# A causal depthwise convolution on TensorE: eight phases, 16 channels and five shifts in place of four phases, 32 channels and nine shifts

### What is the reference?

```python
def conformer_conv(val_b, gate_b, conv_w, conv_b, ln_g, ln_b):
    g = val_b * jax.nn.sigmoid(gate_b)
    c = lax.conv_general_dilated(g, conv_w[:, None, :], window_strides=(1,),
        padding=[(CONV_W - 1, 0)], dimension_numbers=('NWC', 'WIO', 'NWC'),
        feature_group_count=D_B)                 # depthwise, width 31, 512 channels
    c = c + conv_b
    c = layer_norm(c.reshape(bsz, seq, H_B, HD_B), ...)   # 4 groups of 128 channels
    return jax.nn.silu(c).reshape(bsz, seq, D_B)

for l in range(2):
    h = rms_norm(x, norm1_g[l])
    u_a, v_a, val_b, gate_b = split(h @ w_in[l])
    mix = concat([spatial_gating(u_a, v_a, ...), conformer_conv(val_b, gate_b, ...)])
    x = x + mix @ w_out[l]
    x = x + square(relu(rms_norm(x, norm2_g[l]) @ w_ff1[l])) @ w_ff2[l]
return rms_norm(x, final_g)
```

### Which lines change?

The number of phases `PH` becomes 8. The partitions then hold 16 channels times eight phases, a group is eight parts of 128 columns, and the width of 31 needs five shifts. Shifts 0 to 3 fill the ring slot, shift 4 stays in `TP8`. `TP8` now holds one layer's matrices instead of both layers', so it is saved to DRAM once and loaded anew for each layer step. The bfloat16 taps of one layer at a time are kept in `TAPS`. Everything laid out by phase follows: the order of positions within a chunk, the evacuation of the convolution (`conv_evac`), its SiLU and its variance are loops over `PH`. The input parameters of the spatial gate are staged in `VN` instead of `F`.

```diff
-PH = 4
+PH = 8
 NM = TB // PH
 NQ = (KW - 1 + PH - 1) // PH + 1
...
-    tapd = nc.dram_tensor("tapd", [8, 128, 4096], BF16, kind="Internal").ap()
+    tapd = nc.dram_tensor("tapd", [10, 128, 4096], BF16, kind="Internal").ap()
...
-    TAPS = sb("TAPS", [128, 2 * NA, NS], BF16)
+    TAPS = sb("TAPS", [128, NA, NS], BF16)
...
-        r0 = lg * PH
-        steps = [partial(P.op, "dve", spread_mul(TP8[:, r0:r0 + PH, :], TAPS[:, r0:r0 + PH, QS * PH:NS], PH),
-                         reads=[("TAPS", lg // 4), "MASK"], writes=[("TP8", lg // 4, lg % 4)])]
+        r0 = (lg % 4) * PH
+        steps = []
...
+    def save_last():
+        P.op("sp", lambda: nc.sync.dma_start(out=tapd[8], in_=tp8f), reads=tp8k, writes=[("TAPD", 8)], dma="tl")
+
+    def load_last(l):
+        P.op("sp", lambda: nc.sync.dma_start(out=tp8f, in_=tapd[8 + l]), reads=[("TAPD", 8 + l)], writes=tp8k, dma="tl")
...
-                lhs = tapf[:, (a * QS + q) * 128:(a * QS + q + 1) * 128] if q < QS else TP8[:, (l * 4 + gi) * PH + a, :]
+                lhs = tapf[:, (a * QS + q) * 128:(a * QS + q + 1) * 128] if q < QS else TP8[:, gi * PH + a, :]
...
+        if i + 1 < len(layer_steps):
+            load_last((l + 1) % n_layers)
         q = 3
```

More of the change, by code:

```diff
@@ L38 @@
 T_WS, T_BIAS, T_TAP = 0, 1024, 2048
+NF = 2 * NA * NS
 TH = NA * NS
@@ L355, in tap_steps, with last_step @@
             taps = TAPS[:, r0 + a, 0:QS * PH].rearrange("p (q j) -> p q j", j=PH)
-            steps.append(partial(P.op, "dve", spread_mul(out, taps, QS),
-                                 reads=[("TAPS", lg // 4), "MASK"], writes=keys))
-        return steps
+            steps.append(partial(P.op, "dve", spread_mul(out, taps, QS), reads=["TAPS", "MASK"], writes=keys))
+        return steps
+    def last_step(gi, out, keys):
+        r0 = gi * PH
+        shape = [128, PH, CH, PH]
+        return partial(P.op, "dve", partial(
+            nc.vector.tensor_tensor, out=out[:, r0:r0 + PH, :].rearrange("p q (c j) -> p q c j", j=PH),
+            in0=TAPS[:, r0:r0 + PH, QS * PH:NS].unsqueeze(2).to_broadcast(shape),
+            in1=MASK[:].unsqueeze(1).unsqueeze(3).to_broadcast(shape), op=ALU.mult),
+            reads=["TAPS", "MASK"], writes=keys)
     def stage_taps():
@@ L363, in stage_taps @@
         steps = []
[L364 to L367, removed]
-        return steps
+        for k in range(5):
+            if k < 4:
+                steps += tap_steps(4 + k, flat, keys)
+            else:
+                steps += [last_step(gi, flat.rearrange("p (r c) -> p r c", c=128), keys) for gi in range(4)]
+            lg = 4 + k if k < 4 else 9
+            steps.append(partial(P.op, "sp", partial(nc.sync.dma_start, out=tapd[lg], in_=flat),
+                                 reads=keys, writes=[("TAPD", lg)], dma="tg"))
+        return steps
+    tp8k = [("TP8", gi) for gi in range(4)]
+    tp8f = TP8[:].rearrange("p a b -> p (a b)")
+    def save_last():
+        P.op("sp", lambda: nc.sync.dma_start(out=tapd[8], in_=tp8f), reads=tp8k, writes=[("TAPD", 8)], dma="tl")
+    def load_last(l):
+        P.op("sp", lambda: nc.sync.dma_start(out=tp8f, in_=tapd[8 + l]), reads=[("TAPD", 8 + l)], writes=tp8k, dma="tl")
     def save_taps(lg, slot):
@@ L578, in conv_mm @@
             for q in range(NQ):
-                lhs = tapf[:, (a * QS + q) * 128:(a * QS + q + 1) * 128] if q < QS else TP8[:, (l * 4 + gi) * PH + a, :]
+                lhs = tapf[:, (a * QS + q) * 128:(a * QS + q + 1) * 128] if q < QS else TP8[:, gi * PH + a, :]
                 P.op("pe", partial(nc.tensor.matmul, o, lhsT=lhs, rhs=GP[:, gi, a, HALO - q:HALO - q + NM],
                                    start=(q == 0), stop=(q == NQ - 1)),
-                     reads=[("GP", gi), "GPp", ("TP8", l, gi)] + wkey(s_tap), writes=[("PS", b)])
+                     reads=[("GP", gi), "GPp", ("TP8", gi)] + wkey(s_tap), writes=[("PS", b)])
     def conv_red(l, gi):
@@ L746, in build_program @@
     P.op("dve", lambda: nc.vector.memset(TAIL[:], 0.0), writes=[("TAIL", l, gi) for l in range(2) for gi in range(4)])
-    PT = F_f32[:, 0:NPT]
+    PT = F_f32[:, 0:NF]
+    PS_ = VN[:].rearrange("p a b -> p (a b)").bitcast(F32)
+    vnk = [("VN", k) for k in range(8)]
     ftk = [("F", a, b) for a in range(2) for b in range(8)]
-    P.op("sp", lambda: nc.sync.dma_start(out=PT[:, T_TAP:T_TAP + TH], in_=pt_d[:, T_TAP:T_TAP + TH]), writes=["PTT"], dma="pt")
+    P.op("sp", lambda: nc.sync.dma_start(out=PT[:, 0:TH], in_=pt_d[:, T_TAP:T_TAP + TH]), writes=["PTT"], dma="pt")
     run(xload_steps(0, 0, xsrc))
@@ L752, in build_program @@
     run(xload_steps(0, 1, xsrc))
[L753 to L757, removed]
+    P.op("sp", lambda: nc.sync.dma_start(out=PS_[:, 0:T_TAP], in_=pt_d[:, 0:T_TAP]), writes=["PTS"] + vnk, dma="pt2")
+    P.op("sp", lambda: nc.sync.dma_start(out=PT[:, TH:NF], in_=pt_d[:, T_TAP + TH:]), writes=["PTU"], dma="pt")
+    NJF = F_f32[:, NF:NF + 128]
+    WMT = Fb[:].rearrange("p a b c -> p (a b c)")[:, 2 * NF + 256:2 * NF + 256 + 1024]
     P.op("pool", lambda: nc.gpsimd.memset(MASK[:], 0.5), writes=["MASK"])
@@ L776, in cast_taps @@
     def cast_taps(l):
-        P.op("dve", lambda: nc.vector.tensor_copy(out=TAPS[:, l * NA:(l + 1) * NA].rearrange("p a s -> p (a s)"),
-                                                  in_=PT[:, T_TAP + l * TH:T_TAP + (l + 1) * TH]),
-             reads=["PTU" if l else "PTT"], writes=[("TAPS", l)])
+        P.op("dve", lambda: nc.vector.tensor_copy(out=TAPS[:].rearrange("p a s -> p (a s)"),
+                                                  in_=PT[:, l * TH:(l + 1) * TH]),
+             reads=["PTU" if l else "PTT"], writes=["TAPS"])
     cast_taps(0)
@@ L784, in build_program @@
         sl = fids[("tap", gi)] % NSLOT
-        bt.append(tap_steps(gi, tapflat(sl), wkey(sl)))
+        bt.append([last_step(gi, TP8, [("TP8", gi)])] + tap_steps(gi, tapflat(sl), wkey(sl)))
     j_consts()
@@ L789, in build_program @@
         out=WMT.rearrange("p (a j m) -> p a j m", a=8, j=PH),
-        in_=PT[:, T_WS:T_WS + 1024].rearrange("p (a j m) -> p a j m", a=8, j=PH),
+        in_=PS_[:, T_WS:T_WS + 1024].rearrange("p (a j m) -> p a j m", a=8, j=PH),
         pattern=[[0, 8], [1, PH], [PH, MC]], compare_op=ALU.is_ge, fill=0.0, base=0, channel_multiplier=-1),
-         reads=["PTS"], writes=["WMT"])
+         reads=["PTS"] + vnk, writes=["WMT"])
     P.op("pool", lambda: nc.gpsimd.dma_start(out=wmd, in_=WMT), reads=["WMT"], writes=["WMD"], dma="wm")
@@ L817, in late_consts @@
                                 in0=bank(b)[:, (lh % 4) * 128:(lh % 4 + 1) * 128], scalar=pvc(O_SLB, lh),
-                                in1=PT[:, T_BIAS + lh * 128:T_BIAS + (lh + 1) * 128], op0=ALU.mult, op1=ALU.add),
-                 reads=[("PS", b), "PV", "PTS"], writes=["ADD"])
-        P.op("dve", partial(nc.vector.memset, CBS[:], 0.0), reads=["PTT", "PTS", "NJF", "CBC", "ADD", ("TAPS", 0), ("TAPS", 1), "PTU", "WM"],
+                                in1=PS_[:, T_BIAS + lh * 128:T_BIAS + (lh + 1) * 128], op0=ALU.mult, op1=ALU.add),
+                 reads=[("PS", b), "PV", "PTS"] + vnk, writes=["ADD"])
+        P.op("dve", partial(nc.vector.memset, CBS[:], 0.0), reads=["PTT", "PTS", "NJF", "CBC", "ADD", "TAPS", "PTU", "WM"],
              writes=ftk + ["CBS"])
@@ L849, in build_program @@
             late_consts()
+            save_last()
         run(reload)
@@ L979, in build_program @@
                 st_l1 = stage_taps() if q == 0 else st_l1
-                carry = st_l1[q * 8:(q + 1) * 8]
+                n = -(-len(st_l1) // 3)
+                carry = st_l1[q * n:(q + 1) * n]
             merge(ff1_steps(q, 1, fids), carry)
```

### What did one profiled run look like?

The page is one execution under the profiler, slowest core; times in us unless marked ns, Lnnn a source line. Parts: engine busy times, 40 slices in busy tenths (PEclk is TensorE's granted clock), DMA queues, the critical chain, the costliest instruction groups (busy, mean ns, idle before and its releaser), DMA issues.

```text
span 2824.4 us, 39976 instructions; the slowest of 8 cores (2805.0 to 2824.4 us)
## 1 busy us (share of the span) xinstructions
PE 2703.5 (96%) x13157; PEld 1281.3 (45%) x13157; DVE 1382.8 (49%) x2347; ACT 891.2 (32%) x1433; POOL 121.3 (4%) x197
## 2 busy tenths in 40 slices
PE   5889998899999999999998999999999999999998
PEld 2534445344454444544444444444445444454443
DVE  5555445443565434553455533464455644455434
ACT  2431134312453113431244222352233521244113
POOL 2100000000000000000000000000000000000000
PEclk9999999899999999999999999999999999999999
DMA  8999959883471121522156221332227422242201
GB/s 162 226 164 204 199 121 159 218 204 105 150 254 75 67 83 64 176 90 90 42 201 205 75 75 60 135 124 101 76 69 242 151 75 75 75 160 78 77 31 60
DMA packets 151094, 352.95 MB, mean 125 GB/s; under 512 B 16624, under 2 KB 92528, under 8 KB 123632
## 3 DMA queue, kind: packets, MB, share of 16 engines
q0 software_dynamic: 71216, 185.09, 25.7%
q1 hardware_dynamic: 79680, 165.32, 18.1%
HBM read 308.16 MB, written 88.34 MB: 140 GB/s over the span
## 4 chain that ended last, share of the span: by engine, by line
PE 82%; ACT 6%; DMA 5%; DVE 4%; issue 3%; ACTq 0%; SPq 0%; DVEq 0%; POOL 0%; POOLq 0%
PE ps L138 82%; DMA gad<-GP 2%; ACT L138 2%; DMA W<-w_in 1%; ACT GP L138 1%; DMA GP<-spd 1%; ACT U L138 1%; ACT RT L138 1%; DVE MIX L138 1%; DMA MIX<-gad 1%; DVE H L138 1%; DVE X L138 1%; DVE F L138 0%; DVE NSD L138 0%; DVE SIG L138 0%
## 5 line engine op out<-in xcount | busy, mean ns | idle before, releaser
L138 PE MATMUL ps<-H,W 128*128 128x512 bf16 x5632 | 1239.4, 380 | 17.9 <-DMA W<-w_in 11.9
L138 PE MATMUL ps<-F,W 128*128 128x512 bf16 x4096 | 893.3, 379 | 4.8 <-DVE F L138 3.5
L138 PEld LDWEIGHTS ps<-H,W 128*128 128x128 bf16 x5632 | 552.2, 98 | 689.2 <-issue 33.7
L138 DVE TENSOR_TENSOR X<-ps,X 128x512 f32<-128x512 f32 x640 | 435.7, 690 | 623.3 <-PE ps L138 623.2
L138 PEld LDWEIGHTS ps<-F,W 128*128 128x128 bf16 x4096 | 400.6, 98 | 490.0 <-issue 11.3
L138 ACT ACTIVATE SIG<-ps 128x512 f32<-128x512 f32 x320 | 191.2, 598 | 987.7 <-PE ps L138 963.3
L138 DVE TENSOR_TENSOR F<-ps,SIG 128x512 bf16<-128x512 f32 x256 | 176.9, 691 | 258.1 <-ACT SIG L138 252.4
L138 DVE TENSOR_TENSOR F<-ps,RT 128x512 bf16<-128x512 f32 x256 | 176.9, 691 | 214.0 <-ACT RT L138 201.7
L138 ACT ACTIVATE RT<-ps 128x512 f32<-128x512 f32 (+1 forms) x280 | 162.3, 580 | 359.4 <-PE ps L138 355.5
L138 PE MATMUL ps<-MIX,W 128*128 128x512 bf16 x1024 | 238.7, 395 | 32.4 <-DMA MIX<-gad 23.6
L138 PEld LDWEIGHTS ps<-MIX,W 128*128 128x128 bf16 x1024 | 102.7, 101 | 164.5 <-issue 54.4
(11 more groups left out here) (80 smaller groups left out, 958.5 us busy)
## 6 DMA issues: line engine op xcount, KB each, us to landing
W<-wsc POOLq DMA_DIRECT2D x132, 1024.0 KB, 5.5
wsc<-W SPq DMA_DIRECT2D x44, 1024.0 KB, 15.4
W<-w_ff POOLq DMA_DIRECT2D x32, 1024.0 KB, 25.6
W<-tapd SPq DMA_DIRECT2D x28, 1024.0 KB, 8.6
X<-xT SPq DMA_DIRECT2D x64, 256.0 KB, 12.4
outT<-X SPq DMA_DIRECT2D x16, 1024.0 KB, 4.7
MIX<-xT SPq DMA_DIRECT2D x48, 256.0 KB, 3.8
spd<-MIX SPq DMA_DIRECT2D x32, 256.0 KB, 2.2
```

Source lines behind the costliest of these rows:

```text
L138: ins = fn()
```

### What were the times without the change?

| | |
|---|---|
| time, median of 3 runs | 2834.24 us (2833.18 to 2839.81) |
| the profiled execution: time, span | 2825.5 us, 2824.4 us |
| TensorE busy | 2703.5 us, 96%, 13157 products |
| VectorE busy | 1382.8 us, 49%, 2347 instructions |
| ScalarE busy | 891.2 us, 32%, 1433 instructions |
| DMA | 352.95 MB, 125 GB/s in the mean; 16624 of 151094 packets under 512 B |
| chain that ended last | TensorE 82%, ScalarE 6%, DMA 5%, VectorE 4%, issue 3% |
| ScalarE, 320 evacuations of 128x512 from PSUM (`SIG<-ps`) | 598 ns each |
| SiLU of the convolution, 128 operations of 128x256 | 587 to 590 ns each in the median |

### What was expected?

The prediction took TensorE to bound the kernel: 54 us saved by products, less 41 behind ScalarE, less 15 for transfers, about zero, with a little for the clock, gave 2838 us, range 2800 to 2870.

### What happened to the run time?

Slower: a run takes 2.6% more time than it did.

The changed kernel takes 2909.6 us (median of 4 runs, 2907.8 to 2914.7), the kernel before 2834.2 us. The ratio is 1.026, with a 95% interval from 1.024 to 1.028: slower by 2.6%, outside the range that was predicted. The profiled execution has a span of 2906.7 us on its slowest core. In the times of both kernels and of the experiments, executions in which one die ran at a visibly lower clock are left out.

What follows compares the result with a forecast made beforehand.

Steps and rivals of the forecast that it cites:

- what the products save: TensorE, convolution: 144 products of 256 columns (15.7 us) become 160 of 128 (9.0 us), 6.7 us off each of eight steps, 54 us.
- the length of the SiLU and the wait behind it: ScalarE behind the convolution: sixteen SiLUs take 6.2 us, 2.1 us more per pair of groups; 5.1 us a step, 41 us, given back.
- the wait for the GELU: TensorE behind both pairs of groups: already waits for the GELU that frees its banks, 32.7 us in all.
- The other terms: Whole kernel: 54 us saved by products, less 41 us behind ScalarE, less 15 us for transfers, about zero.
- a little for the clock: TensorE products after longer waits: some may also stay at half clock; a little was added, without a stated size.
- the transfers: Spread and gather: twice as many pieces, 256 bytes instead of 512; one or two us more in most steps, 15 us.
- the set-up has slack: Set-up of the kernel: claimed to have slack, so no cost was put in the sum.
- the extra 1 MB reload of each step: Reload in each layer step: claimed to have slack, so no cost was put in the sum.

### Why was the prediction wrong?

**The outcome and its main cause.** The kernel became 2.6% slower (2909.6 against 2834.2 us), because what the change takes off TensorE, 54 us, is smaller than what it makes TensorE wait (212.2 us in all instead of 106.8 on the slowest core), and many of the longer waits are followed by products at half clock. The largest single cost by these runs is the SiLU in sixteen operations of 128 columns for a pair of groups instead of eight of 256. With the SiLU alone put back to four operations a group the new kernel took 2858.8 us (its ratio to the kernel before fell from 1.026 to 1.007); with the split alone put into the kernel before, that one took 2864.5 us instead of about 2830, in a single run. The other two are the 256-byte pieces of the two re-layouts through DRAM (with 512-byte pieces 2867.8 us, ratio 1.0115) and the building of the second layer's matrices (spread out better: 2881.2 us, ratio 1.0152). With all three taken out the kernel took 2817.5 us, ratio 0.996: 92 us less than the new kernel, though the three alone gave 51, 42 and 28.

**Right: what the products save.** It was said that a product of 128 columns goes by every 56 ns, so that 160 of them take 9.0 us in a layer step where 144 of 256 columns took 15.7. Measured: five in 0.28 us. With the three costs out, TensorE's recorded busy time fell by 52.9 us, against 54 predicted; 239 missing records make that agreement rougher than it looks.

**Right: the length of the SiLU and the wait behind it.** 6.2 us were predicted for sixteen, 6.27 measured. About 5.1 us a step were to be given back in front of ScalarE; the two waits grew by 2.3 and 1.8 us a step (1.26 to 3.52, 1.54 to 3.31), 4.0 us. What was misread is the size of the old wait: of the 32.7 us given for the wait for the GELU, 12.3 are the wait behind the second pair; that behind the first pair stands in another row, with 10.0 us. The sum did not use it.

**Wrong, a term that was mis-sized: the clock.** The other terms come to 2 us of loss, so "a little for the clock" was some 2 us in the predicted 2838. The granted clock fell from 0.987 to 0.969 of full speed, so the share of the span lost to it, (1 - clock) x span, went from 37 to 90 us; part of that falls into idle time, so 53 us is an upper bound of what it cost. A balance gives an estimate: on the slowest cores the waits grew by 105.4 us, the products save 54, and the span grew by 82.3; some 30 us are left, and they are put down to slower products. It also explains in part why putting the SiLU back gained so much: all waits together fell by 36.5 us on the slowest core (those on ScalarE by 41.7, those for the gather rose), and the time by 51. Averaged over the eight cores, putting back the staging, the pieces and the SiLU took 1.2, 1.2 and 1.4 us off the span for each microsecond of waiting that went with it; the split of the SiLU alone in the old kernel cost 1.6 us for each on one core (38.5 us of span, 23.9 of waits).

**Wrong: the transfers.** "One or two us more in most steps, 15 us." The wait for the spread rose from 5.8 to 51.0 us on the slowest core, that for the gather from 23.6 to 26.5 (in the first step from 13.9 to 25.9). With 512-byte pieces alone put back, the new kernel took 42 us less. Two things were taken one by one that meet. The third spread of a step lands while two or more 1 MB weight refills are in flight: by the trace it took 8.2 to 13.0 us before the change and 11.1 to 17.7 after it. And TensorE comes to the third group 3.8 us sooner (11.7 us after the first group's start instead of 15.5 in one step). In that step the spread landed as fast as before, 11.1 and 11.2 us after its issue; before, TensorE came 2.0 us after the data, and now it waits 2.2 us. With 256-byte pieces alone the old kernel lost 19 us, nearly all in the first step (waits of 24.1 instead of 13.9 us for its gather) and little at the spread; with 512-byte pieces the new kernel still waited up to 24.8 us for the spread. Even then, and with the other two costs out as well, the third spread took 10.6 to 18.1 us on the slowest core; what delays it there is open. The Trainium skill, "DMA: Bandwidth & Descriptors", section "Specifications", gives 512 bytes as the least transfer for line rate, with read-modify-write below it; the trace agrees in direction, as the 256 KB that a gather stores landed in 2.6 us when it was the first and in 5.3 us as the second in a quiet step, and had taken 2.3 and 2.5.

**Wrong: "the set-up has slack".** The matrices of the second layer are built during the first step's feed-forward part, 41 operations in thirds instead of 24, with five stores of one staging buffer instead of four. VectorE stood still for 33.8 us behind those stores, three times for about 10 us, and could not empty TensorE's banks; before it had been 13.2 us, and TensorE had waited 1.3 us for it. Now three waits of TensorE of 4.2, 5.7 and 3.9 us, with a granted clock of 0.53 to 0.78 in the 5 us around them, made this part 184.1 us long instead of 165.5. With the same work in five stretches it took 164.0 us, and the kernel 28 us less. The prediction had read one step's convolution and had not followed the staging through the new counts. The other half of that step held: no wait of TensorE is put down to the extra 1 MB reload of each step.

**What stays open.** With all three costs out, more than 40 us of the 54 are still missing. On the slowest core TensorE still waits 33 us more than before (139.7 us in all, against 106.8), and of that the spread alone 30 (35.5 against 5.8); the rest fits the granted clock of 0.979 instead of 0.987. No run took these waits away. The evacuation of the convolution by VectorE, too, is now sixteen operations in 4.23 us where it was eight in 3.23, which the prediction did not price; no run put it back, and the waits directly behind it are small (4.0 us). The interval of the run with all three out (0.992 to 1.0005) does not show a gain beyond doubt, and the split of the SiLU alone in the old kernel rests on one run. That the SiLU costs more than the pieces of the transfers is likely, but their intervals overlap (ratios 1.003 to 1.011 and 1.003 to 1.020 with each put back).

### What carries over to other kernels?

Where TensorE is busy 96% of the time and other engines are fitted closely around it, count what a new tile size does to each of them: halving the columns of an operation with a fixed part (0.50 to 0.39 us here, for half the work) and halving the pieces of a transfer both lengthen chains that TensorE waits for. Price a new wait at 1.2 to 1.6 times its length (what the runs here gave, waits summed over all causes), and look in the stretch behind it for the granted clock. When an engine gets faster, look up which transfers landed just in time for it, and recount every set-up that was cut to the old number of operations.

### What was not expected of the hardware?

- Waits of TensorE cost more than their length: in a layer step with about 4.4 us more of waiting, 6.0 us more passed on the same core, and the five us that began 1 us after a wait of 6.6 us had a granted clock of 0.56. A wait of 2.2 us was enough as well: behind it 128-column products ran 107 ns apart instead of 56 for some 3 us.
- Two activations in a row on ScalarE overlap if neither waits for the other (0.39 us each at 128 columns, with a duration of 0.48). With a wait on the neighbour in every second one it was 0.49 us each.
- In a layer step with no first weight loads, the store of a gather (256 KB to DRAM) in 256-byte pieces landed in 2.6 us as the first of two and in 5.3 us as the second, with the first load behind it in flight; in 512-byte pieces in 2.3 and 2.5 us.
